# Attention loop with forget sums as row products, value pages of four samples a pass, and the channel mean amid the projection

## The diff under test

The forget sums of the prompt (the cumulative sums of `logf`) are made once, as 16 rows in each half of the partitions, and are kept negated in `c_rows`. A head's bias is then one product: a column of the identity, broadcast as weights, picks the head's row and adds it to all 128 queries. The scores and row statistics of pass i+1 are issued ahead of the remaining work of pass i, with two buffers for the probabilities. A pass now reads two pages of each of four samples, four passes make a group of four samples, and masking and turning of the heads happen once for each group. VectorE's four rounds of taps follow the statistics of the next pass. The mean is formed after five tiles of the attention projection instead of before it, the variance after seven. The small load of `logf_row` is issued by ScalarE's queue instead of SyncE's.

```diff
@@ trunk_step: buffers
-        decay = [a.rearrange("p (h a c) -> p h a c", h=2, c=P) for a in (asc[:, 768:1536], la_cols[:, 0:768])]
-        probs = asc[:, 1536:2304].rearrange("p (h c) -> p h c", h=2)
+        c_rows = asc[:, 0:3 * P]
+        probs = [a.rearrange("p (h c) -> p h c", h=2) for a in (asc[:, 1536:2304], asc[:, 768:1536])]
-        own_heads = proj[:, 2 * CH:2 * CH + 512]
+        own_heads = proj[:, 2 * CH:2 * CH + D]
+        LOOP_ROUNDS = 4
@@ sync
-            sp.wait_ge(sem["logf_stored"], 32)
-            sp.dma_start(logf_row[:, :], lfs_rows.rearrange("s (o h) -> o s h", o=1))\
-                .then_inc(sem["logf_new_loaded"], 16)
...
-            for r in range(4):
-                load_pages(vpages, 0, r, 4 + r, K_USES)
+            def load_values(i):
+                for a in range(4):
+                    load_pages(vpages, 2 * a + i // 4, i % 4, 4 + 4 * (i % 2) + a, i // 2 + (0 if i % 2 else K_USES))
+            load_values(0)
             sp.wait_ge(sem["scores_done"], NS)
             sp.wait_ge(sem["self_done"], 1)
             sp.wait_ge(sem["kv_stored"], 16 * 2 * NT)
-            for r in range(4):
-                load_pages(vpages, 1, r, 8 + r, 0)
-            for s in range(2, NS):
-                for r in range(4):
-                    load_pages(vpages, s, r, 4 + 4 * (s % 2) + r, s // 2 + (0 if s % 2 else K_USES))
-                if s < 6:
-                    load_w(proj_w[0][:, :, 256 * (s - 2):256 * (s - 1)], SEC, s - 2)
+            load_values(1)
+            for i in range(2, NS):
+                load_values(i)
+                if i < 6:
+                    load_w(proj_w[0][:, :, 256 * (i - 2):256 * (i - 1)], SEC, i - 2)
@@ tensor
             with pe.Fori(3, SEC - 1) as s:
                 section(s)
 
+            pe.wait_ge(sem["logf_done"], 1)
+            for base in (0, 64):
+                out = pb[6][base:base + H, 0:2 * P]
+                mm(out[:, 0:P], logf[:, 0, :], tri[:, :], start=True, stop=False)
+                mm(out[:, P:2 * P], logf[:, 0, :], onesm, start=False, stop=False)
+                last = mm(out[:, P:2 * P], logf[:, 1, :], tri[:, :], start=False, stop=True)
+            last.then_inc(sem["forget_sums"], 1)
             section(SEC - 1, range(0, 2))
...
-            def head_pair(i):
-                par = i % 2
-                pe.wait_ge(sem["pair_staged"], i + 1)
+            def scores(i):
                 for hh in range(2):
                     if i:
-                        pe.wait_ge(sem["probs_done"], i * 2 + (hh - 1))
-                    r = slice(64 * hh, 64 * hh + 64)
-                    s0, s1 = pb[hh][:, 0:P], pb[hh][:, P:3 * P]
-                    mm(s0, qT[r, i, 0:P], kT[r, i, 0:P], start=True, stop=False)
-                    mm(s0, decay[par][:, hh, 0, :], after, start=False, stop=True)
-                    mm(s1, qT[r, i, P:2 * P], kT[r, i, 0:SEQ], start=True, stop=False)
-                    mm(s1[:, 0:P], decay[par][:, hh, 1, :], after, start=False, stop=False)
-                    mm(s1, decay[par][:, hh, 2, :], ones_after[:, :], start=False, stop=True)\
+                        pe.wait_ge(sem["scores_read"], i * 2 + (hh - 1))
+                    r, c = slice(64 * hh, 64 * hh + 64), slice(64 * hh, 64 * hh + H)
+                    column = 64 * hh + 2 * i + hh
+                    mm(pb[hh][:, 0:3 * P], ident[c, column:column + 1].to_broadcast([H, P]), c_rows[c, :],
+                       start=True, stop=False)
+                    mm(pb[hh][:, 0:P], qT[r, i, 0:P], kT[r, i, 0:P], start=False, stop=False)
+                    mm(pb[hh][:, P:3 * P], qT[r, i, P:2 * P], kT[r, i, 0:SEQ], start=False, stop=True)\
                         .then_inc(sem["scores_mm"], 1)
...
+            def values(i, odd):
+                group, slots = i // 4, 4 + 4 * (i % 2)
+                if i % 4 == 0 and not odd and group:
+                    pe.wait_ge(sem["own_masked"], group)
+                if not odd:
+                    for a in range(4):
+                        pe.wait_ge(full[slots + a], 32 * (i // 2 + 1) + (0 if i % 2 else 32 * K_USES))
+                g = 2 * (i % 4) + odd
+                for half in range(2):
+                    for a in range(4):
+                        v = ring[:, slots + a, odd * D + half * 512:odd * D + (half + 1) * 512]
+                        last = mm(pb[5 + half][32 * a:32 * a + 32, :], S_smp[:, g, 32 * a:32 * a + 32], v,
+                                  start=g == 0, stop=False)
+                        if odd and half:
+                            last.then_inc(free[slots + a], 1)
...
             pe.wait_ge(sem["proj_used"], 2 + 8 * SEC)
+            pe.wait_ge(sem["forget_rows"], 1)
+            scores(0)
             pe.wait_ge(sem["sample_exps"], 1)
             for i in range(NS):
-                head_pair(i)
+                if i + 1 < NS:
+                    scores(i + 1)
+                values(i, 0)
+                turn_probs(i)
+                if i == 4:
+                    turn_own_heads(0)
+                values(i, 1)
+                prompt_values(i)
...
-            pe.wait_ge(sem["conv_done"], 3)
-            for k in range(KT):
-                last = mm(pb[6][:, 0:TOK], onesm, y_conv[:, k, :], start=(k == 0), stop=(k == KT - 1))
-            last.then_inc(sem["mean_mm"], 1)
             pe.wait_ge(sem["att_done"], 1)
-            pe.wait_ge(sem["smp_out"], NS + 1)
-            project(attT, SEC, sem["gated"], 0, range(0, 2))
+            pe.wait_ge(sem["smp_out"], 3)
+            project(attT, SEC, sem["gated"], 0, range(0, 5))
+            pe.wait_ge(sem["conv_done"], 3)
...
+            project(attT, SEC, sem["gated"], 0, range(5, 7))
...
+            project(attT, SEC, sem["gated"], 0, range(7, 8))
@@ scalar
-            def stage(i, par):
-                for hh in range(2):
-                    for a, (rows, t) in enumerate(((tri[:, :], 0), (onesm, 0), (tri[:, :], 1))):
-                        last = copy(decay[par][:, hh, a, :], rows, logf[:, t, i * 2 + hh:i * 2 + hh + 1])
+            exps(0)
+            for i in range(NS):
+                divide(i)
+                copy_probs(i)
+                if i + 1 < NS:
+                    exps(i + 1)
                 act.wait_ge(sem["prompt_read"], i + 1)
                 copy(attT[:, i, 0:SEQ], pb[4][:, 0:SEQ]).then_inc(sem["oT_copied"], 1)
@@ vector
+            statistics(0)
+            done = 0
+            for i in range(NS):
                 dve.wait_ge(sem["exps"], i * 2 + 2)
-                v.reciprocal(psums, psums).then_inc(sem["row_stats"], 1)
+                v.reciprocal(psums[i % 2], psums[i % 2]).then_inc(sem["recips"], 1)
+                if i + 1 < NS:
+                    statistics(i + 1)
+                for done in range(LOOP_ROUNDS * i, LOOP_ROUNDS * (i + 1)):
+                    late_round(done)
+                if i % 4 == 3:
+                    mask_own_heads(i // 4)
+                if i == 4:
+                    keep_samples(0)
```

More of the change, by code:

```diff
@@ L118, in trunk_step @@
         small = sb("small", [P, 448])
-        own_mask = sb("own_mask", [P, 2, H // 2])
-        half_rows = sb("half_rows", [P, 2])
+        own_mask = sb("own_mask", [P, 2, H])
+        quarter_rows = sb("quarter_rows", [P, 4])
         def sec(s):
@@ L203, in trunk_step @@
         self_s = small[0:NS, 144:160]
-        nmax = small[:, 160:164].rearrange("p (h a) -> p h a", h=2)
-        psums = small[:, 164:168].rearrange("p (h a) -> p h a", h=2)
+        nmax = [small[:, 160 + 4 * i:164 + 4 * i].rearrange("p (h a) -> p h a", h=2) for i in range(2)]
+        psums = [small[:, 384 + 4 * i:388 + 4 * i].rearrange("p (h a) -> p h a", h=2) for i in range(2)]
         smax = small[:, 168:169]
@@ L361, in _ @@
             sp.wait_ge(sem["att_done"], 1)
-            sp.wait_ge(sem["own_turned"], NS)
+            sp.wait_ge(sem["own_turned"], 2)
             sp.wait_ge(sem["pad_zeroed"], 1)
@@ L461, in _ @@
                 first, second, third, fourth = (
-                    ident[:, 32 * a + 16 * par + 8 * (a % 2):32 * a + 16 * par + 8 * (a % 2) + 8] for a in range(4))
+                    ident[:, 32 * a + 16 * par:32 * a + 16 * par + 16] for a in range(4))
                 nc.gpsimd.tensor_tensor(own_mask[:, par, :], first, second, ALU.add)
@@ L467, in _ @@
                 nc.gpsimd.tensor_tensor(own_mask[:, par, :], own_mask[:, par, :], fourth, ALU.add)
-            nc.gpsimd.memset(half_rows[:, :], 0.0)
+            nc.gpsimd.memset(quarter_rows[:, :], 0.0)
             for a in range(4):
                 fence()
-                nc.gpsimd.memset(half_rows[32 * a:32 * a + 32, a % 2:a % 2 + 1], 1.0)
+                nc.gpsimd.memset(quarter_rows[32 * a:32 * a + 32, a:a + 1], 1.0)
             fence()
@@ L485, in _ @@
             nc.gpsimd.memset(out_sb, 0.0)
-            pool.wait_ge(sem["v_mm"], NS)
+            pool.wait_ge(sem["v_mm"], 2)
```

(160 more changed lines are left out.)

40 lines of the change are left out of this document (11 added, 29 removed).

## The computation

```python
# 256 prompt rows and 8 sample rows; 16 heads of 64; 8 cached pages of 128 rows for each sample
proj = x @ w_in                                  # q | k | v | forget | u_val | u_gate | g_attn | g_conv
logf = log_sigmoid(f + b_forget)
# prompt: c = cumsum(logf); softmax over keys up to the query
s    = q @ k.T / sqrt(64) + c[query] - c[key];  att = softmax(mask(s)) @ v
# samples: 8 cached pages and the new row
s    = q @ k_all.T / sqrt(64) + sum of logf after the key;  att = softmax(s) @ v_all
# convolution branch: u = u_val * sigmoid(u_gate)
conv = silu(layer_norm(depthwise_conv_31(u) + conv_b))
mix  = (sigmoid(g_attn) * (att @ w_attn_proj) + sigmoid(g_conv) * (conv @ w_conv_proj)) @ w_out
h    = layer_norm(alpha * x + mix)
y    = layer_norm(alpha * h + top-4-of-32 experts(h))
```

## Baseline

| | before |
|---|---|
| time, median of 3 | 1507.15 us (1506.61 to 1507.64) |
| the profiled execution: its own time, its span | 1513.61 us, 1512.0 us |
| busy over the span: PE, DVE, ACT, POOL | 1428.7, 623.7, 297.5, 189.2 us |
| DMA over the span | 526.80 MB, mean 348 GB/s |
| chain that ended last: PE, DMA, DVE | 44%, 40%, 6% of the span |
| VectorE's wait for the row of new log forget values, before the loop | 9.2 us, once (to 229.47 us) |
| VectorE's waits for the scores in the loop, 268 to 373 us | 4.7 us in 8 waits |

### Its profile

How to read it: one execution, slowest core, us unless ns; L and a number is a source line. 1 busy time by engine, 2 the same in 40 slices (tenths; PEclk the granted TensorE clock), 3 DMA queues, 4 the chain that set the end, 5 groups by cost and what they waited for, 6 DMA issues and landing times.

```text
span 1512.0 us, 22420 instructions
## 1 busy us (share of the span) xinstructions
PE 1428.7 (94%) x6955; PEld 673.7 (45%) x6956; DVE 623.7 (41%) x1389; ACT 297.5 (20%) x746; POOL 189.2 (13%) x205
## 2 busy tenths in 40 slices
PE   8988899899999999999999999999999999999996
PEld 6766686344774333333333333333333333333333
DVE  0498868998324332232322323233232232323224
ACT  1202012444301312111211211121121121112111
POOL 1345530000000000100100010000010011001000
PEclk9999999999999899999999999999999999999998
DMA  9799986892941899999999999899999999999853
GB/s 273 234 358 373 379 288 268 318 371 96 355 161 49 326 364 418 417 418 417 418 417 417 418 417 418 321 351 418 418 418 418 417 417 417 416 418 417 349 212 140
DMA packets 148146, 526.80 MB, mean 348 GB/s; under 512 B 21317, under 2 KB 62846, under 8 KB 115323
## 3 DMA queue, kind: packets, MB, share of 16 engines
q1 hardware_dynamic: 112302, 389.69, 66.2%
q0 software_dynamic: 34816, 134.23, 22.4%
q10 hardware_dynamic: 989, 2.40, 0.4%
HBM read 522.83 MB, written 4.40 MB: 349 GB/s over the span
## 4 chain that ended last, share of the span: by engine, by line
PE 44%; DMA 40%; DVE 6%; SPq 3%; DVEq 3%; issue 2%; ACT 1%; POOL 0%; POOLq 0%; ACTq 0%
DMA ring<-in_w_down 23%; DMA ring<-in_w_gate_up 15%; PE pb L878 14%; PE pb L541 9%; PE pb L898 8%; PE pb L827 2%; DVEq L1338 2%; PE pb L861 2%; PE pb L634 1%; DVEq L1304 1%; DVE proj L1395 1%; PE pb L733 1%; PE pb L886 1%; DVE proj L1401 1%; SPq L266 1%
## 5 line engine op out<-in xcount | busy, mean ns | idle before, releaser
L878 PE MATMUL pb<-ring,v_nat 128*64 128x512 f32 x2176 | 512.5, 602 | 12.8 <-DMA ring<-in_w_gate_up 11.4
L878 PEld LDWEIGHTS pb<-ring,v_nat 128*64 128x64 f32 x2176 | 144.1, 137 | 279.8 <-issue 257.2
L898 PE MATMUL pb<-ring,proj 128*64 128x512 f32 x1088 | 250.4, 597 | 12.1 <-DMA ring<-in_w_down 11.3
L541 PE MATMUL pb<-xT,ring 128*128 128x264 f32 x1024 | 238.2, 395 | 17.1 <-DMA ring<-in_w_in 16.3
L541 PEld LDWEIGHTS pb<-xT,ring 128*128 128x128 f32 x1024 | 198.0, 194 | 55.9 <-issue 17.0
L494 POOL DMA_DIRECT2D ring<-in_w_down x128 | 91.5, 715 | 1015.6 <-PE pb L898 860.2
L1055 ACT COPY v_nat<-pb 128x512 f32<-128x512 f32 (+1 forms) x108 | 62.9, 585 | 645.2 <-PE pb L827 340.0
L898 PEld LDWEIGHTS pb<-ring,proj 128*64 128x64 f32 x1088 | 73.4, 136 | 158.3 <-issue 129.9
L1690 DVE TENSOR_TENSOR xT<-xT,pb 128x264 f32<-128x264 f32 x256 | 92.5, 423 | 92.8 <-PE pb L861 92.8
L1647 DVE COPY v_nat<-pb 128x512 f32<-128x512 f32 x34 | 23.5, 691 | 194.4 <-PE pb L878 194.4
L457 POOL TENSOR_TENSOR ring<-ring 128x1024 f32<-128x1024 f32 x32 | 87.0, 2725 | 88.6 <-DMA ring<-in_cache_k 41.8
(11 more groups left out here) (304 smaller groups left out, 996.2 us busy)
## 6 DMA issues: line engine op xcount, KB each, us to landing
ring<-in_w_gate_up SPq DMA_DIRECT2D x256, 1024.0 KB, 16.7
ring<-in_w_down POOLq DMA_DIRECT2D x128, 1024.0 KB, 16.3
ring<-in_cache_k SPq DMA_DIRECT2D x64, 512.0 KB, 6.9
ring<-in_cache_v SPq DMA_DIRECT2D x64, 512.0 KB, 6.1
ring<-in_w_in SPq DMA_DIRECT2D x28, 1024.0 KB, 9.7
ring<-q_scratch SPq DMA_DIRECT2D x8, 512.0 KB, 9.3
ring<-in_w_attn_proj SPq DMA_DIRECT2D x4, 1024.0 KB, 9.3
ring<-in_w_out SPq DMA_DIRECT2D x4, 1024.0 KB, 12.2
```

The lines of the kernel that those rows point to most:

```text
L541: last = mm(pb[m % 2][:, 0:TOK], w[:, k, (m % 2) * P:(m % 2 + 1) * P], src[:, k, :], start=(k == 0), stop=(k == KT - 1))
L878: last = mm(pb[b][half * CAP:(half + 1) * CAP, :], lhs, ring[:, place, c0:c0 + 512], start=c == 0, stop=c == KT - 1)
L898: last = mm(pb[b][half * CAP:(half + 1) * CAP, :], act_buf[:, 2 * k + t, :], ring[:, place + k, c0:c0 + 512], start=k == 0 and t == 0, sto ...
```

## Measured

New time over old: 1.004, so close to no change.

| | before | after |
|---|---|---|
| time, median | 1507.15 us (5 runs, 1506.38 to 1511.10) | 1513.99 us (5 runs, 1512.65 to 1514.23) |
| ratio | | 1.004, 95% interval 1.0025 to 1.0054 |
| the profiled execution: its own time, its span | 1513.61 us, 1512.0 us | 1512.65 us, 1511.1 us |
| busy: PE, DVE, ACT, POOL | 1428.7, 623.7, 297.5, 189.2 us | 1424.3, 628.8, 283.1, 183.2 us |

The change makes the kernel slower, by about 6 us. The two profiled executions hide this: the one of before happens to be 6.5 us above its own median.

A forecast was written before the change was run, and what follows sets the result against it. VectorE and TensorE, both nearly full but serialized in the attention loop, were taken as the bound, with everything after hanging on the loop's end. Ending it about 10 us earlier took 1507 to 1497 us, 1489 to 1506 in 8 of 10 cases.

The forecast's parts named there:

- the late mean: After the loop: the 3.67 us mean only moves behind five projection tiles; normalisation ends close before the convolution projection, perhaps 1 us.
- its sum of 10 us: Whole kernel: the attention loop ends about 10 us earlier, so the time is 1507 less 10; faster 0.82.
- VectorE's 8.4 us without work in the loop: Attention loop: with scores and row statistics one pass ahead VectorE should stop waiting, up to 8.4 us gained.
- The saving on the maskings: Attention loop, VectorE: the eight head maskings of 679 ns are halved, 2.7 us gained.
- the unhidden start: Start of the loop: the first pass waits unhidden for its exponentials, about 2 us lost.
- four products less for a pair of heads: Loop, TensorE: a pair loses four products of 128 or 256 columns, gains two of 384; about 0.8 us less a pass.
- TensorE stays below VectorE in the loop: Attention loop: with about 0.8 us less a pass, TensorE's work should stay below VectorE's.
- its way to slower: Loop: slots freed only at a pass's end, loads start late, loop keeps 105 us; 1510 us in all; slower 0.09.
- a late normalisation that adds 3 us: Before the convolution projection at 415.81 us: if the loop keeps its 105 us, the late normalisation adds 3 us.
- The early forget row: Before the loop: the earlier load removes VectorE's wait, but bias products stand behind TensorE's full queue; given nothing.

The follow-up runs named there:

- the second trace of before: The kernel before, nothing changed, traced once more: 1509.05 us in the profiled execution; timed median on the same chip 1508.92 us (13 runs).

## Looking back

### Why the prediction was wrong

The forecast was 1497 us, 10 us faster, from 1489 to 1506 us; measured was 1513.99 us, against 1507.15 us, which is slower and outside the range.

**The main cause: the late mean.** The prediction let the convolution's mean move behind five tiles of the attention projection at the price of perhaps 1 us, and its sum of 10 us did not even take that off. It costs 7 us. With the mean alone put back ahead, the changed kernel takes 1506.86 us, 7.1 us less; with the mean alone made late, the old kernel takes 1516.23 us against 1508.92 us, 7.3 us more. Three things make up the loss. Set against the trace with the mean put back, the trace of the changed kernel has 2.7 us more of waiting behind the variance, 1.0 us in a hole no longer filled, and 4.5 us in slower products; the convolution projection ends 7.7 us later in it.

- The chain behind the variance was not summed. Scale and shift 0.45, root 0.38, reciprocal 1.82, scaling 2.37 and swish 4.10 us are 9.1 us in series, and of TensorE's work only one projection tile of 3.56 us and some small products remain to cover them. TensorE stands still for 3.75 us, for the sums over the router's weights that VectorE forms behind the scaling, and again for 1.17 us, for the swish; when the variance comes after two tiles it waits 2.25 us once. The 1.82 us for a reciprocal of 128x264 are four times the 0.44 us of a multiply-add on the same shape. The Trainium skill, "VectorE: DVE Perf Modes", section "First, the fixed hardware budget", says that reciprocal is an iterative divide with a repeat count of 8; the trace agrees in kind, by 1.82 against 0.44 us.
- The mean had filled a hole. Ahead of the attention projection TensorE waits about 1 us for VectorE to scale the sample columns; the mean's 3.67 us ran there without a gap, and without it the wait is bare.
- The clock. With the late mean TensorE is granted half its speed, the 1.2 GHz level, for part of the attention projection: 0.50 in the window from 371 to 376 us of the changed kernel, 1.00 with the mean put back. Its first five tiles take 20.84 us in place of 17.8; in the old kernel with the late mean they take 19.73 us. After the pauses behind the variance the convolution projection is below full clock as well: 0.91 over 31.5 us, against 0.95 over 30.1 us with the mean put back. The Trainium skill, "TensorE: Matmul & The Clock Gate", Part 1, lists 1.2 GHz as the state of an idle array and 2.4 GHz as that of a busy one. The rows agree in direction: ahead of the convolution projection stand the pauses of 3.75 and 1.17 us, and from 366 to 371 us, ahead of the first slow stretch, TensorE was busy for 2.96 of 5 us (3.86 us with the mean put back), though with no single pause above 1.14 us. A pause of 2.25 us ahead of the convolution projection was followed by 28.70 us in one trace of the old kernel and by 30.3 us in another, so one pause does not settle the clock.

**The loop: a gain of 4 us was taken for 10.** The prediction read VectorE's 8.4 us without work in the loop as waits that issuing the scores a pass ahead would remove. Only 4.7 us were waits for scores (3.0 to 5.0 us in four traces with the old loop); most of the rest are short gaps between operations, which stay. Of the 7.3 of 103 us without work that remain, 3.3 us are waits at the start of the loop and about 4 us such gaps. From its first row statistics to its last masking VectorE takes 105.8 to 107.9 us in four traces with the old loop and 103.1, 103.1 and 103.8 us in three with the new one. Some 3 us of that is work, which fell from 98.9 to 95.8 us; the time without work fell by only about 1 us. The mechanism was right in part: within the loop the waits for scores are gone. The saving on the maskings was right (four operations of 686 ns less), and the unhidden start came, at 3.3 us instead of 2: 1.05 us of waiting for the first exponentials, and 2.2 us for scores that TensorE computed at a granted clock of 0.56. On TensorE the prediction counted four products less for a pair of heads and 0.8 us less a pass. In fact six go, three for each head, and a head's scores take 1.68 instead of 2.31 us in the chain, about 1.3 us less a pass. TensorE stays below VectorE in the loop, as forecast (88.95 against 95.71 us).

**The hand-over gives half of that back.** From VectorE's last masking to the start of the convolution projection the kernels with the old loop and the early mean take 39.8 to 40.9 us, the new loop with the mean put back 42.2 to 42.6 us. TensorE is late there: it waited 3.1 us for the last value pages of the changed kernel, and turns of the convolution state, the spread of the sums and sixteen instead of eight small products stand after the last masking. The prediction had named this as its way to slower, at 1510 us: a pass frees its four slots only at its end, the pages come late and the loop keeps its 105 us. The pages do come late, and they are on the path: in the chain of waits of the new loop, from 275 to 365 us, their landings take 31.5%, and no VectorE instruction stands in it. But VectorE's work beside it is about as long, and the loop did not keep its 105 us. Taking 4 MB of weights out of the loop's transfers, with the mean put back, left the time at 1506.48 us against 1506.86 us. The other part of that way to slower, a late normalisation that adds 3 us, was the right mechanism at less than half its size.

**The early forget row.** The prediction gave nothing to the earlier load of the row of new log forget values, and alone, in the old kernel, it did nothing: 1509.93 us against 1508.63 us (ratio 0.9992 to 1.0018). What it is worth beside the new loop is not shown, as the changed kernel was not run without it. In the traces the new loop's first row statistics stand at 263.3 us, 2.5 to 4.6 us ahead of three traces of the old loop with the late row. This lead does not show in full in the times: with the mean put back the whole change gains 2 us against before. Part of it goes in the convolution projection, 30.1 us there against 28.6 us in the second trace of before; the rest stays open.

The sum without that lead: about 4 us from the loop, some 2 us back at the hand-over, 7 us lost to the late mean, which is about 5 us slower; measured were 6.8 us between medians, 6 us by the ratio. That it comes this close is partly luck, since the lead of the first statistics and the slower projection are left out of it. The 7 us are shown by two runs; the 4 and the 2 us are read from traces.

### What to carry to other kernels

Before a reduction and its normalisation are moved behind other work, add up the whole serial chain behind it, on every engine, and compare it with the work that is still left to cover it; what it is moved out of may have been a hole that it filled for nothing. Idle time of a nearly full engine is not all waiting: take the waits from the list of waits, since gaps between operations stay when the waits go. When a wait has been taken out of a loop, read its chain of waits anew: another path, here slots, issues and landings, may be just as long. Where two executions of one kernel differ by as much as the change, compare several traces stage by stage before explaining a difference.

### What the hardware showed unexpectedly

- A reciprocal of 128x264 f32 in PSUM takes 1.82 us, a multiply-add of the same shape 0.44 us.
- TensorE's granted clock stood at 0.50 from 371 to 376 us of the changed kernel although no single pause in the 5 us before was longer than 1.14 us; it had been busy for 2.96 us of them, partly with products of four columns.
- SyncE spends about 1.1 us on each value page whose address it reads first, 8.7 us for the eight pages of a pass, as these lines of the chain of the changed kernel show (two reads of the page number, one transfer, each):

```profile
287.11 0.27 SPq L266
287.42 0.15 SPq L266
287.81 0.33 SPq L268
288.19 0.27 SPq L266
...
295.82 9.78 DMA ring<-in_cache_v
```

- Executions of one kernel on one core spread by 4 to 8 us where the mean is early (before: 1505.66 to 1511.36 us in 19 runs), and by 1.6 us in the few runs of the two kernels where it is late (five and four). Two traces of before differ by 5 us ahead of the expert loop while that loop's length agrees to 0.4 us.
